# Expert gates applied at the PSUM copy, and an adding gather into the residual rows

**Profile.** The page is one execution under the profiler, slowest core; times in us unless marked ns, Lnnn a source line. Parts: engine busy times, 40 slices in busy tenths (PEclk is TensorE's granted clock), DMA queues, the critical chain, the costliest instruction groups (busy, mean ns, idle before and its releaser), DMA issues.

```text
span 1883.8 us, 42874 instructions
## 1 busy us (share of the span) xinstructions
PE 1734.6 (92%) x19064; PEld 1240.9 (66%) x19064; DVE 621.8 (33%) x1062; ACT 352.2 (19%) x612; POOL 175.2 (9%) x223
## 2 busy tenths in 40 slices
PE   7999999999999599999999996499999999999980
PEld 5454445899987244668887774477777777777760
DVE  3846765666675711211111112411111111111106
ACT  3124333122222310202222232000100010001002
POOL 3000000131312400000000000220000000000003
PEclk9999999999998899999999998699999999999995
DMA  5433110232023222530000032399999999999747
GB/s 199 151 118 129 44 34 23 52 75 72 18 69 135 84 104 71 176 141 8 12 12 23 12 143 80 139 364 395 373 391 368 391 369 390 370 389 370 301 177 267
DMA packets 92134, 331.63 MB, mean 176 GB/s; under 512 B 15894, under 2 KB 38540, under 8 KB 83180
## 3 DMA queue, kind: packets, MB, share of 16 engines
q1 hardware_dynamic: 78732, 278.51, 40.5%
q0 software_dynamic: 9600, 38.57, 6.1%
q10 hardware_dynamic: 3696, 12.98, 1.7%
HBM read 284.13 MB, written 40.66 MB: 172 GB/s over the span
## 4 chain that ended last, share of the span: by engine, by line
PE 88%; DVE 7%; issue 2%; ACT 1%; DVEq 1%; DMA 0%; SPq 0%; ACTq 0%
PE bank L1113 19%; PE bank L692 13%; PE bank L1134 12%; PE bank L1012 6%; PE bank L1076 6%; PE bank L972 6%; PE bank L910 2%; DVE arena L1485 2%; PE bank L1105 2%; PE bank L1068 2%; PE bank L921 2%; PE bank L990 1%; PE bank L1040 1%; PE bank L998 1%; PE bank L918 1%
## 5 line engine op out<-in xcount | busy, mean ns | idle before, releaser
L1113 PEld LDWEIGHTS bank<-arena 128*64 128x64 f32 x8448 | 353.5, 138 | 29.7 <-issue 29.7
L1113 PE MATMUL bank<-arena 128*64 128x96 f32 x8448 | 359.7, 248 | 4.9 <-DVE arena L1962 4.9
L692 PE MATMUL bank<-arena 128*128 128x512 f32 x576 | 249.8, 593 | 2.6 <-DVE arena L1480 1.8
L1134 PE MATMUL bank<-arena 128*96 128x512 f32 x528 | 232.2, 592 | 1.5 <-DVE arena L1969 1.5
L692 PEld LDWEIGHTS bank<-arena 128*128 128x128 f32 x576 | 108.8, 190 | 140.1 <-issue 140.1
L1134 PEld LDWEIGHTS bank<-arena 128*96 128x96 f32 x528 | 84.4, 165 | 124.8 <-issue 123.0
L1969 DVE TENSOR_TENSOR arena<-arena,bank 128x384 f32<-128x384 f32 x33 | 18.3, 555 | 338.5 <-PE bank L1113 338.5
L1012 PE MATMUL bank<-arena 128*128 128x128 f32 x1024 | 119.5, 276 | 1.0 <-DVE arena L1806 1.0
L1012 PEld LDWEIGHTS bank<-arena 128*128 128x128 f32 x1024 | 117.1, 192 | 2.1 <-issue 1.8
L1076 PE MATMUL bank<-arena 128*128 128x512 f32 x256 | 111.3, 593 | 1.2 <-ACT arena L1380 1.2
L972 PE MATMUL bank<-arena 128*128 128x512 f32 x256 | 110.3, 592 | 0.8 <-issue 0.8
(11 more groups left out here) (314 smaller groups left out, 2011.5 us busy)
## 6 DMA issues: line engine op xcount, KB each, us to landing
arena<-in_w_exp_gate SPq DMA_DIRECT2D x33, 2048.0 KB, 8.9
arena<-in_w_exp_up SPq DMA_DIRECT2D x33, 2048.0 KB, 10.9
arena<-in_w_exp_down SPq DMA_DIRECT2D x33, 2048.0 KB, 9.6
d_y<-arena ACTq DMA_DIRECT2D x33, 384.0 KB, 7.4
arena<-in_w_in_tiles SPq DMA_DIRECT2D x18, 512.0 KB, 3.7
d_y<-arena POOLq DMA_DIRECT2D x1, 8064.0 KB, 37.2
arena<-in_x SPq DMA_DIRECT2D x4, 1024.0 KB, 8.5
arena<-in_w_mix_out SPq DMA_DIRECT2D x2, 2048.0 KB, 8.5
```

Of the source, the lines that this page charges most:

```text
L692: m = pe.matmul(banks[2 * s + h][:, :], wring[s][:, k, :], hT[:, k, 512 * h:512 * h + 512], start=(k == 0), stop=(k == KT - 1))
L1113: m = pe.matmul(bank[h:h + 64, f * CAP:(f + 1) * CAP], w[:, k, f * P + h:f * P + h + 64], xbT[s][:, k, :], start=(k == 0), stop=(k == KT - 1))
L1134: m = pe.matmul(banks[5 + h][0:CAP, :], hidT[:, k, :], WD[s][:, k, 512 * h:512 * h + 512], start=(k == 0), stop=(k == 3))
```

**Starting point.**

| what | before |
|---|---|
| median of three runs | 1886.36 us |
| profiled execution, its own time | 1885.5 us |
| its span, and mean granted TensorE clock | 1883.8 us, 0.959 |
| TensorE busy (matmul) | 1734.6 us, 92% of the span |
| VectorE, ScalarE, GpSimd busy | 621.8, 352.2, 175.2 us |
| chain of waits, TensorE's share | 88% |
| last down projection ends | 1831.8 us |
| first and last of the 16 gathers issued | 1837.86 and 1858.49 us |
| first add of gathered rows | 1846.44 us |
| last output scaling ends | 1880.5 us |

**Reference program.**

```python
def run_block(args):
    tok, gate, e = args
    xb = hf[tok]
    hid = jax.nn.silu(xb @ w_gate[e]) * (xb @ w_up[e])
    return (hid @ w_down[e]) * gate[:, None].astype(xb.dtype)
...
out = jnp.zeros_like(hf).at[slot_tok].add(y.reshape(n_slots, D_MODEL).astype(hf.dtype))
...
x = x + hierarchical_moe(h, ...)
return rmsnorm(x, norm_final_w)
```

**Modification.** A second set of 16 one-hot matmuls (TensorE) builds a table `gtab` of the gate of every slot, beside the one that builds the table of token indices. `d_slot` holds pairs (token, gate) for the overflow blocks. The copies out of PSUM multiply by the gate of each slot. The final gathers no longer land in buffers of their own: they are issued with an add, straight into `Xr`, first choices of all tiles and then second choices, the second waiting for the first of its tile. The final norm goes tile by tile. The overflow block's index and gate share one load, which waits for the result copies of the block before it.

```diff
-        idx = [ints[0:CAP, 62 + s:63 + s] for s in range(2)]
-        zint = unit(49)[0:CAP, 0:NE + OVER].bitcast(I32)
-        d_slot = nc.dram_tensor("d_slot", (SLOTS, 1), I32).ap()
+        idx = ints[0:CAP, 62:63]
+        over_gate = ints[0:CAP, 63:64].bitcast(F32)
+        zint = unit(49)[0:CAP, 0:2 * (NE + OVER)].bitcast(I32)
+        d_slot = nc.dram_tensor("d_slot", (SLOTS, 2), I32).ap()
+        MG = unit(18)[:, 0:512].rearrange("p (k e) -> p k e", k=2 * TT)
+        gtab = unit(18)[0:CAP, 512:512 + NE]
+        slot_gate = unit(18)[:, 544:576].rearrange("p (k o) -> p k o", o=2)
+        slot_pair = unit(18)[:, 544:576].bitcast(I32).rearrange("p (k o) -> p k o", o=2)
...
-        yg = [[unit(26 + 2 * s + a) for a in range(2)] for s in range(TT)]
...
-                                                tokid[:, k % TT:k % TT + 1], None).then_inc(sem("slot_written"), 16)
+                                                slot_pair[:, k, :], None).then_inc(sem("slot_written"), 16)
...
             def gather_block(n, loads, done, lead):
 
                 pool.wait_ge(sem("xT_ps"), n * 2 + 2 * lead)
-                pool.dma_start(idx[0], d_slot[ds(n * CAP, CAP), :]).then_inc(sem("idx_loaded0"), 16)
+                pool.wait_ge(sem("y_evac0"), n + 1)
+                pool.wait_ge(sem("y_evac1"), n + 1)
+                pool.dma_start(ints[0:CAP, 62:64], d_slot[ds(n * CAP, CAP), :]).then_inc(sem("idx_loaded0"), 16)
                 pool.wait_ge(sem("idx_loaded0"), loads * 16 + 16)
                 pool.sem_inc(sem("pool_waits"), 1)
-                pool.indirect_dma_start(xb[0], None, d_xn, bass.IndirectOffsetOnAxis(ap=idx[0], axis=0)).then_inc(sem("xb_loaded0"), 16)
+                pool.indirect_dma_start(xb[0], None, d_xn, bass.IndirectOffsetOnAxis(ap=idx, axis=0)).then_inc(sem("xb_loaded0"), 16)
...
             pool.wait_ge(sem("y_stored0"), n_over * 16 + (16 + 16 * (NE // 2)))
             pool.sem_inc(sem("pool_waits"), 1)
             pool.wait_ge(sem("y_stored1"), 16 + 16 * (NE // 2))
-            for i in range(TT):
-                for a in range(2):
-                    pool.indirect_dma_start(yg[i][a], None, d_y, bass.IndirectOffsetOnAxis(ap=slots_i[:, a * TT + i:a * TT + i + 1], axis=0)
-                                            ).then_inc(sem(f"yg_loaded{i}"), 16)
+            for a in range(2):
+                for i in range(TT):
+                    if a == 1:
+                        pool.wait_ge(sem(f"yg_loaded{i}"), 16)
+                    pool.indirect_dma_start(Xr[:, i, :], None, d_y, bass.IndirectOffsetOnAxis(ap=slots_i[:, a * TT + i:a * TT + i + 1], axis=0),
+                                            compute_op=ALU.add).then_inc(sem(f"yg_loaded{i}"), 16)
...
@@ -1092,6 +1100,10 @@
             for k in range(2 * TT):
                 m = pe.matmul(banks[0][0:CAP, 0:NE], OH[:, k, :], MT[:, k, :], start=(k == 0), stop=(k == 2 * TT - 1))
             m.then_inc(*reach("index_ps"))
+            pe.wait_ge(*reached("mg_ready"))
+            for k in range(2 * TT):
+                m = pe.matmul(banks[4][0:CAP, 0:NE], OH[:, k, :], MG[:, k, :], start=(k == 0), stop=(k == 2 * TT - 1))
+            m.then_inc(*reach("gates_ps"))
 
             pe.sem_inc(sem("xT_ps"), 4)
             pe.sem_inc(sem("up_ps"), 2)
...
-            def down_act(s, n, ns):
+            def down_act(s, n, ns, gate):
                 stored = sem("y_stored0") if s == 0 else sem("y_stored1")
                 act.wait_ge(sem("dn_ps"), n * 2 + 5)
                 act.wait_ge(stored, ns * 16 + 16)
-                act.activation(ysb[s][:, 0:512], banks[5][0:CAP, :], ACT.Copy).then_inc(sem("y_evac0"), 1)
+                act.activation(ysb[s][:, 0:512], banks[5][0:CAP, :], ACT.Copy, scale=gate).then_inc(sem("y_evac0"), 1)
                 act.wait_ge(sem("y_evac0"), n + 2)
                 act.wait_ge(sem("y_evac1"), n + 2)
                 act.dma_start(d_y[ds(n * CAP, CAP), :], ysb[s]).then_inc(stored, 16)
...
-                down_act(s, n, ns)
+                down_act(s, n, ns, gtab[:, ds(n, 1)])
...
+                    act.wait_ge(sem("idx_loaded0"), o * 16 + 16)
+                    down_act(0, o + NE, o + NE // 2, over_gate)
...
-            for half in range(2):
-                with act.Fori(4 * half, 4 * half + 4) as i:
-                    act.wait_ge(sem("y_added"), i * 2 + 2)
-                    act.activation(unit(16), Xr[:, ds(i, 1), :].rearrange("p o d -> p (o d)"), ACT.Square, accum_out=ss[:, ds(i, 1)]).then_inc(sem("ss_ready"), 1)
-                    act.drain()
-                act.wait_ge(sem("ms_ready"), 3 + half)
-                act.activation(rstd[:, 4 * half:4 * half + 4], rstd[:, 4 * half:4 * half + 4], ACT.Sqrt).then_inc(sem("rms_ready"), 1)
+            for i in range(TT):
+                act.wait_ge(sem(f"yg_loaded{i}"), 32)
+                act.activation(unit(16), Xr[:, i, :], ACT.Square, accum_out=ss[:, i:i + 1])
+                act.drain()
+                act.activation(rstd[:, i:i + 1], ss[:, i:i + 1], ACT.Sqrt, bias=eps_col, scale=1.0 / D).then_inc(sem("rms_ready"), 1)
...
             m.then_inc(*reach("onehot_ready"))
+            dve.tensor_tensor(MG[:, 0:8, :], O2[0], c3(gates[:, 0:8], NE), ALU.mult)
+            dve.tensor_tensor(MG[:, 8:16, :], O2[1], c3(gates[:, 8:16], NE), ALU.mult).then_inc(*reach("mg_ready"))
+            dve.tensor_copy(slot_gate[:, :, 1:2], gates[:, :].rearrange("p (k o) -> p k o", o=1))
+            for a in range(2):
+                dve.tensor_copy(slot_pair[:, 8 * a:8 * a + 8, 0:1], tokid.rearrange("p (k o) -> p k o", o=1))
             dve.wait_ge(*reached("index_ps"))
             dve.tensor_copy(itab[0:CAP, :], banks[0][0:CAP, 0:NE]).then_inc(*reach("index_ready"))
...
+            dve.wait_ge(*reached("gates_ps"))
+            dve.tensor_copy(gtab, banks[4][0:CAP, 0:NE])
...
-            def down_dve(s, n, ns):
+            def down_dve(s, n, ns, gate):
                 dve.wait_ge(sem("dn_ps"), n * 2 + 6)
                 dve.wait_ge(sem("y_stored0") if s == 0 else sem("y_stored1"), ns * 16 + 16)
-                dve.tensor_copy(ysb[s][:, 512:1024], banks[6][0:CAP, :]).then_inc(sem("y_evac1"), 1)
+                dve.tensor_scalar(ysb[s][:, 512:1024], banks[6][0:CAP, :], gate, None, ALU.mult).then_inc(sem("y_evac1"), 1)
...
-                down_dve(s, n, ns)
+                down_dve(s, n, ns, gtab[:, ds(n, 1)])
...
+                    dve.wait_ge(sem("idx_loaded0"), o * 16 + 16)
+                    down_dve(0, o + NE, o + NE // 2, over_gate)
...
-            def add_rows(i):
-                dve.wait_ge(sem(f"yg_loaded{i}"), 32)
-                for a in range(2):
-                    dve.scalar_tensor_tensor(Xr[:, i, :], yg[i][a], gates[:, 8 * a + i:8 * a + i + 1], Xr[:, i, :], ALU.mult, ALU.add).then_inc(sem("y_added"), 1)
-                    dve.drain()
-
-            def final_scale(half):
-
-                r = slice(4 * half, 4 * half + 4)
-                dve.wait_ge(sem("ss_ready"), 26 + 4 * half + 4)
-                dve.tensor_scalar(rstd[:, r], ss[:, r], 1.0 / D, EPS, ALU.mult, ALU.add).then_inc(sem("ms_ready"), 1)
-                if half == 0:
-                    add_rows(5)
-                dve.wait_ge(sem("rms_ready"), 3 + half)
-                dve.reciprocal(rstd[:, r], rstd[:, r])
-                dve.drain()
-                for i in range(4 * half, 4 * half + 4):
-                    dve.scalar_tensor_tensor(ost[i], Xr[:, i, :], rstd[:, i:i + 1], wfin, ALU.mult, ALU.mult).then_inc(sem("out_ready"), 1)
-
-            for i in range(5):
-                add_rows(i)
             dve.wait_ge(sem("wfin_loaded"), 16)
-            final_scale(0)
-            add_rows(6)
-            add_rows(7)
-            final_scale(1)
+            for i in range(TT):
+                dve.wait_ge(sem("rms_ready"), i + 3)
+                dve.reciprocal(rstd[:, i:i + 1], rstd[:, i:i + 1])
+                dve.drain()
+                dve.scalar_tensor_tensor(ost[i], Xr[:, i, :], rstd[:, i:i + 1], wfin, ALU.mult, ALU.mult).then_inc(sem("out_ready"), 1)
```

More of the change, by code:

```diff
@@ L69, in program @@
             "dve_marks": ["pcol_ready", "ldrow_ready", "rkc_ready", "s5_angle", "w2_ready", "v1_ready", "trig_ready", "kk_ready", "states_done",
-                          "gn_centred", "gn_var", "l1_ready", "dv_ready", "marks_ready", "onehot_ready", "index_ready", "slots_ready"],
+                          "gn_centred", "gn_var", "l1_ready", "dv_ready", "marks_ready", "onehot_ready", "mg_ready", "index_ready", "slots_ready"],
             "act_marks": ["s5_dt", "s5_trig", "dwda_ready", "rks_ready", "gn_sq", "gn_std", "exp_l1", "exp_dv"],
-            "pe_marks": ["pcol_ps", "dt_ps", "c_ps", "rks_ps", "ranks_ps", "index_ps"],
+            "pe_marks": ["pcol_ps", "dt_ps", "c_ps", "rks_ps", "ranks_ps", "index_ps", "gates_ps"],
             "pool_marks": ["ident_ready", "consts_a", "consts_b", "reset_a", "reset_b", "bd_zero", "toe_zero", "router_consts"],
@@ L1424, in _ @@
```

(44 more changed lines are left out.)

**Predicted.** TensorE was taken to bound the experts, DMA transfer the tail. Overflow block some 8 us, router 2 us, gathers 44 us from about 1851, then norm and last store: span near 1912, 1914 device time; predicted 1910 us, 1882 to 1924 in 8 of 10.

**Outcome.** The edit cost 1.1% of the run time.

The changed kernel takes 1907.49 us (median of 4 runs, 1905.35 to 1912.21) against 1887.16 us for the kernel before. The ratio is 1.0111, with a 95% interval of 1.0080 to 1.0142, so it is slower by about 20 us. The forecast was 1910 us.

What follows compares the result with a forecast made beforehand.

Steps and rivals of the forecast that it cites:

- The 32 experts themselves do not change: Expert blocks: TensorE bounds them (92% busy) and the gate multiplications ride on copies hidden behind it, so no change.
- The overflow block, forecast at 8 us: Overflow block: its list load now waits for the last result copy (about 1809.7 us), so transposes start some 8 us later.
- the 3.1 us from the list's load to the gather: Overflow block: time from issuing the slot list's load to issuing the gather of token rows, put at 3.1 us.
- The other term, gather to transposes: Overflow block: from the gather to the transposes 4.2 us, as for the first expert, putting the transposes at about 1817.
- The router, forecast at 2 us: Router: 16 gate products (5.3 us) delay the first gather by 4 us; about 2 us reach the first expert.
- The adds leave VectorE's path: Tail: VectorE's adds, which began only at 1846.4 us and then held everything, leave the path; transfer is left.
- An adding gather at twice the engine time: Final gathers: each also reads its destination, so 16 x 2.8 = 44 us from about 1851 us, landing about 1904.
- Six or seven output stores: Tail: six or seven output stores of 1.3 us each compete with the gathers before the last one lands.
- The rival of the forecast: Tail: adds cost the engines nothing, tail shrinks some 11 us, kernel about 1885 us; no own chance, within 0.5% got 0.24.

**Why the prediction was right, and where it was not.**

The forecast was 1910 us with slower as the likeliest outcome; 1907.49 us was measured, against 1887.16 us before. The main cause has two parts. Ahead of the overflow block, the load of its slot list was made to wait for the last expert's result copies: TensorE then idles, and the stretch from the last expert's down projection to the end of the overflow block's grew from 29.9 to 42.6 us. With the list alone loaded early again that stretch was 29.7 us and the kernel took 1898.1 us. In the tail (the stretch from there to the end), gathers that add move 211 GB/s where plain ones move 383, and the tail grew from 52.0 to 61.0 us. With the old end alone put back the kernel took 1897.62 us, with both put back 1885.22 us (ratio 0.9989, interval 0.9973 to 1.0005).

- **The 32 experts themselves do not change: right but for about 1 us.** They run at 18.64 us per expert in both kernels, though the multiplying copies are a little longer (0.68 and 0.75 us, from 0.59 and 0.69 us): these are hidden behind TensorE. The stage as a whole grew from 591.6 to 593.3 us, of which 1.2 us are two pauses of TensorE inside a gate projection for which the profile names no cause. With only the gate table and the multiplying copies left the stage took 592.9 us. The forecast had nothing of this, and the cause stays open.
- **The overflow block, forecast at 8 us: right in kind, mis-sized.** The slot list of this block was now loaded only behind the last expert's result copies. The trace has 12.6 us. The term that was off is the 3.1 us from the list's load to the gather, taken from a moment at which the DMA engines were 0.01 busy; it measured 7.5 us. The overflow block's 2 MB of down weights are issued 1.5 us ahead of the list, and between 1815 and 1817 us, while GpSimd waits, the engines are 1.01 busy at 385 GB/s. With the weights held back until the list had landed, GpSimd's wait fell from 6.96 to 3.49 us, and the gather behind it was delayed in its stead (8.65 us to TensorE, from 3.89), and the kernel took 1912.7 us, no less than the changed one. In both kernels it was the transfer issued next behind the 2 MB that came late. The other term, gather to transposes, was forecast at 4.2 and measured 3.9 us; 0.8 us from the end of the copy to the list's load were not in the forecast. That makes the transposes 13.1 us later; the rest of the block was 0.5 us shorter.
- **The router, forecast at 2 us: wrong.** The step that failed is that the first gather must wait until the sixteen extra products, which stand ahead of its signal, are done, and so slips by 4 us. The signal went out before they were done: the gather was issued at 1202.26 us, while the last of the products started only at 1203.9. It slipped by 1.5 us (8.4 us after the start of the index products, from 6.9). VectorE then set the start of the first expert as before, and the whole cost 0.1 us (15.96 instead of 15.86 us from the index products to the first gate projection).
- **The adds leave VectorE's path: right.** With the same gathers but without the add, the tail took 41.7 us instead of 52.0, so the freed VectorE and the norm by tiles are worth 10.3 us; the forecast had 11. With plain gathers and VectorE's adds put back in the changed kernel the tail took 50.1 us, so 1.9 of the 10.3 us come without moving the adds.
- **An adding gather at twice the engine time: the mechanism holds, the size was over.** The forecast was 2.8 us for 512 KB, or 44 us for sixteen (the product is 44.8), from doubling the time of the plain ones. Measured are 2.5 us (211 GB/s), 40 us for sixteen. The last gather landed at 1900.5 us where 1904 was forecast, though the gathers started later than forecast. Leaving the add out of the same gathers raised the rate to 380 to 415 GB/s at an unchanged busy share and took 19.3 us out of the tail; with only eight of sixteen adding, the tail took 52.6 us, between 41.7 and 61.0. The Trainium skill, "Collectives: The Full Stack", section "The bandwidth ceiling: the fold count and why AG ≠ RS ≠ AR", says of the ring collectives that a ReduceScatter runs at half the rate of an AllGather, since its add needs two source reads where a copy needs one. The ratio here is near that, 211 to 383; that the second read is the reason is inferred, as no run counts the reads.
- **The sum.** The overflow block came out 4.6 us short and the router 1.9 us over. The forecast tail was 70 us (from 1831.8 + 8 + 2 to 1912 us) and the measured one 61.0, so 9 us over. All of it lies ahead of the last landing: without the router's 2 us, the forecast has 64 us from the end of the overflow block's down projection to the last gather's landing (1839.8 to 1904 us) where 54.9 were measured, and 6 us behind it where 6.1 were measured. The gathers were put at 44 us and took 40 (8.4 MB at 211 GB/s). Six or seven output stores were put ahead of the last landing, and by then the bytes of about four and a half had moved (2.35 MB). The transfers were to begin 11 us behind the down projection (at 1851 us) and began some 8 us behind it. The misses partly cancel, so the total is closer than its terms.

The rival of the forecast was an add that costs the engines nothing, with the kernel at 1885 us. It falls: with the add left out the kernel took 1888.09 us, near that number, and with it 1907.49 us.

**What to carry to other kernels.**

Before an add is moved into a transfer, look at the DMA engines' busy share at that place: here they were full already, the add nearly doubled the bytes' price (19.3 us for sixteen gathers of 512 KB), and that outweighed the 10.3 us won by relieving VectorE. When a second field is packed into a small load, check that the first is not made to wait for the second's buffer: the index had been fetched during the block ahead, and once the gate came with it by one load, which waits for the result copies of the block before, the overflow block's transposes came 13 us late. A wait measured while the DMA engines are quiet is not the one to be expected at a place where 2 MB are issued just ahead.

**What the runs showed of the hardware.**

- An adding indirect gather costs GpSimd 1.55 us an instruction, a plain one 0.94 us, and the DMA engines 2.5 us for 512 KB instead of about 1.3.
- TensorE's semaphore increment behind a run of matmuls released GpSimd 2 us before these matmuls ended (1202.26 us against a modelled end of 1204.3; the last of them started at 1203.9 us). Here an increment that is an instruction of its own did not mark their end.
- A load of 768 bytes kept GpSimd waiting 6.96 us behind a 2 MB load from another queue, 3.49 us with that load held back and the last result's store still ahead, and 2.28 us with the DMA engines idle. The Trainium skill, "DMA: Bandwidth & Descriptors", section "Queues, rings and completion order", says that an engine alternates between its queues packet by packet. The small load here still came only when the large one was nearly through (the DMA engines' share falls from 0.88 between 1817 and 1819 us to 0.08 in the next 2 us), so such turns did not shield it; no run shows why.
- Multiplying by a column of factors made the copy of 96x512 out of PSUM 0.09 us longer on ScalarE and 0.06 us on VectorE.
